# Expert stage: the store of finished rows and the gather of a token block tied to the up products

### What does this kernel compute?

```python
def expert_block(args):
    xb, e = args
    return (jax.nn.silu(xb @ w_gate[e]) * (xb @ w_up[e])) @ w_down[e]

yb = lax.map(expert_block, (buf.reshape(n_blocks, MOE_BLOCK, D), block_expert)).reshape(n_blocks * MOE_BLOCK, D)
return jnp.zeros_like(h).at[t_s].add(yb[pos] * w_s[:, None].astype(h.dtype))
```

### What does the change do?

ScalarE issues the store ahead of `act_turned`, behind a wait for the first half of the up products of its own step. GpSimd gets, ahead of the scatter and the gather of its loop, a wait on `e_u`. For a loop index `j` it wants `4 * (j - 1) + 1`, which is the first half of the up products of step `2j - 2`; the wait on `e_xt` that was there alone is for a block turned in step `2j - 5`.

```diff
                 nc.scalar.activation(esg, bank(0)[:, 0:256], ACT.Silu).then_inc(e_sg, 1)
+                if j >= 3 and j % 2:
+                    act.wait_ge(e_u, 2 * j + 1)
+                    store_block(act, (j - 3) // 2)
                 if j % 2 and j + 1 < NST:
                     act_turned((j + 1) // 2)
-                if j >= 3 and j % 2:
-                    store_block(act, (j - 3) // 2)
                 if j:
                     act_down(j - 1)
...
             for j in range(NGB):
                 if j >= 2:
                     pool.wait_ge(e_xt, j - 1)
+                    pool.wait_ge(e_u, 2 * 2 * (j - 1) + 1)
                 if j == 2:
                     pool.wait_ge(m_route, ROUTE_DST)
                 if j >= 4:
```

### Where does the old version spend its time?

One profiled execution on the slowest core, in us unless ns is written; L12 is line 12 of the kernel. 1 busy time (PEld: TensorE's weight loads), 2 busy tenths in 40 slices (PEclk: granted clock), 3 DMA queues, 4 the chain that ended last, 5 costly groups with the idle time before them and its releaser, 6 DMA issues.

```text
span 2518.4 us, 42315 instructions
## 1 busy us (share of the span) xinstructions
PE 2360.0 (94%) x16568; PEld 1602.4 (64%) x16568; DVE 1280.6 (51%) x2068; ACT 816.0 (32%) x1598; POOL 895.1 (36%) x816
## 2 busy tenths in 40 slices
PE   6999999999999999999899999999987999889994
PEld 3555787777777777776677767776464444444453
DVE  5337565666336566786959936885452111101115
ACT  3132223232222233325368632221142322222224
POOL 0001443443666656665845445661000000000003
PEclk9999999999999999999999999999998999999998
DMA  8231111112212212421201234433037556856436
GB/s 334 86 148 67 46 56 51 53 56 88 91 47 77 68 46 82 159 92 34 90 27 41 85 136 134 166 119 136 0 143 277 205 194 264 322 231 264 148 136 235
DMA packets 83546, 316.84 MB, mean 126 GB/s; under 512 B 10444, under 2 KB 37652, under 8 KB 59540
## 3 DMA queue, kind: packets, MB, share of 16 engines
q1 hardware_dynamic: 71252, 280.57, 30.4%
q0 software_dynamic: 8928, 22.03, 2.6%
q10 hardware_dynamic: 3168, 11.54, 1.1%
HBM read 711.76 MB, written 63.71 MB: 308 GB/s over the span
## 4 chain that ended last, share of the span: by engine, by line
PE 72%; DVE 9%; DMA 8%; ACT 4%; issue 3%; POOL 2%; SPq 1%; DVEq 0%; ACTq 0%; POOLq 0%
PE psum L836 24%; PE psum L1813 9%; PE psum L724 9%; PE psum L612 8%; DMA arena<-in_moe 7%; PE psum L1668 5%; PE psum L1797 4%; PE psum L1395 2%; ACT arena L2143 1%; PE psum L636 1%; PE psum L1283 1%; PE psum L1257 1%; POOL arena L2342 1%; PE psum L1610 1%; PE psum L1383 1%
## 5 line engine op out<-in xcount | busy, mean ns | idle before, releaser
L836 PE MATMUL psum<-arena 128*128 128x288 f32 x3360 | 863.6, 410 | 19.2 <-ACT cst L924 6.7
L836 PEld LDWEIGHTS psum<-arena 128*128 128x128 f32 x3360 | 623.1, 191 | 201.8 <-issue 19.4
L1813 PE MATMUL psum<-arena 128*32 128x256 f32 x5632 | 325.2, 387 | 26.3 <-DMA arena<-in_moe 24.9
L1813 PEld LDWEIGHTS psum<-arena 128*32 128x32 f32 x5632 | 179.5, 112 | 158.1 <-DMA arena<-in_moe 31.9
L724 PE MATMUL psum<-arena 128*128 128x288 f32 x896 | 217.4, 406 | 0.0
L612 PE MATMUL psum<-arena 128*128 128x384 f32 x624 | 207.7, 492 | 2.9 <-issue 2.9
L724 PEld LDWEIGHTS psum<-arena 128*128 128x128 f32 x896 | 170.2, 190 | 47.2
L2459 POOL DMA_INDIRECT y_raw<-arena,small x22 | 23.5, 1067 | 483.0 <-PE psum L1782 411.9
L2342 POOL TENSOR_TENSOR arena<-arena,cst 128x288 f32<-128x288 f32 (+1 forms) x204 | 178.8, 879 | 29.6 <-ACT arena L930 9.3
L2262 ACT ACTIVATE arena<-psum 32x512 f32<-32x512 f32 x174 | 102.3, 588 | 225.8 <-PE psum L1797 224.3
L612 PEld LDWEIGHTS psum<-arena 128*128 128x128 f32 x624 | 118.0, 191 | 89.1 <-issue 11.9
(11 more groups left out here) (610 smaller groups left out, 3405.5 us busy)
## 6 DMA issues: line engine op xcount, KB each, us to landing
arena<-in_moe SPq DMA_DIRECT2D x532, 1024.0 KB
arena<-in_gate SPq DMA_DIRECT2D x28, 1024.0 KB, 5.2
arena<-in_ada SPq DMA_DIRECT2D x12, 2048.0 KB, 9.6
gate_raw<-arena SPq DMA_DIRECT2D x128, 144.0 KB, 1.8
arena<-gate_raw SPq DMA_DIRECT2D x32, 576.0 KB, 4.0
y_rows<-arena ACTq DMA_DIRECT2D x22, 512.0 KB, 3.3
arena<-in_br SPq DMA_DIRECT2D x8, 1024.0 KB, 6.3
y_save<-arena SPq DMA_DIRECT2D x3, 2304.0 KB, 8.4
```

The lines of the kernel that those rows point to most:

```text
L836: last = nc.tensor.matmul(bank(6 + i % 2)[:, 0:NQ4], w[:, k, :], x[:, k, :], start=(k == 0), stop=(k == 3))
L1813: last = nc.tensor.matmul(bank(w)[o:o + 32, 0:256], x[:, a:a + 32], wset[i][:, 4096 * w + 512 * k + 256 * h:4096 * w + 512 * k + 256 * (h ...
```

### What were the times without the change?

| what | value |
|---|---|
| time, median of 3 runs (lowest, highest) | 2521.75 us (2517.28, 2522.55) |
| profiled execution, its own time | 2520.3 us |
| span of its profile | 2518.4 us |
| TensorE matmul busy, share of the span | 94% |
| ScalarE, VectorE, GpSimd busy | 32%, 51%, 36% |
| TensorE idle ahead of gate and up products (L1813), put down to expert weights | 24.9 us |
| VectorE product of the hidden values (L3139), mean of one | 421 ns |
| granted TensorE clock, mean | 0.983 |

### What did the forecast say?

The prediction took TensorE to set the pace of the expert stage. It summed 56 us of late transposes, less some 12 us of weight waits, with the store at zero, to +44 us: 2566 us, range 2540 to 2598.

### Did it help?

Run time went up by 2.1%.

The changed kernel took 2570.14 us (median of 4 runs, 2568.71 to 2572.85) against 2519.52 us for the kernel before in the same comparison: a ratio of 1.0206, with a 95% interval of 1.0189 to 1.0223. The profiled execution has a span of 2569.7 us, 51.3 us over that of before, and a mean granted TensorE clock of 0.974, where before had 0.983.

The account below looks back on a forecast made before the run.

Parts of the forecast that it names:

- The earlier store: ScalarE's store in the odd step: issued some 3 us sooner, nothing waits on it soon, counted as zero.
- The gather of a token block: GpSimd's gather: bears its delay, landing 5.6 us after issue with more than one full step until its block is turned.
- The chain scatter, `act_down`, Silu, product, transposes: Even steps, s from 2 to 19: held scatter makes the hidden transposes 3.1 us late, 18 times, 56 us.
- the same landing in every step: Scatter in the held even steps: lands 4.0 us later, applied to all 18 steps.
- Weights that load on during the pauses: Expert stage: next step's weights keep loading, taking back some 12 of the 24.9 us TensorE waits for weights.
- The other side: Scatter lands almost at once, spread transfers remove most weight waits: about 2502 us; chance of faster by over 0.2% 0.05.

### Why the change made it slower, and where the prediction held and missed

The change made the kernel 2.06% slower, 2570.14 against 2519.52 us. The main cause is the new wait on GpSimd, which holds not only the gather of a token block but also the scatter of the sample rows ahead of it. For GpSimd's loop index `j` it waits for the first half of the up products of step `2j - 2`. The scatter issued there is the one that ScalarE's `act_down`, the copy of finished results from PSUM to the buffer `yr` at the end of step `2j - 3`, waits for before it overwrites `yr`. So ScalarE stands still across the step border, and the Silu of the next step, which follows in its program, comes late; VectorE's product and TensorE's hidden transposes come late in turn. TensorE pauses in 16 even steps, 57.3 us in all. The kernel before, with the wait put ahead of that scatter alone, took 2578.45 us (ratio 1.0242, 1.0214 to 1.027). The changed kernel, with only the Silu taken from behind `act_down`, took 2514.33 us (ratio 0.9984, 0.9972 to 0.9997).

The Trainium skill, in "PSUM — Partial Sum Buffer", section "Engine vs sequencer instructions", says that ScalarE, VectorE and GpSimd work through strict first-in, first-out queues. The trace agrees: the Silu began 0.03 us after `act_down` ended (2097.50 + 2.39 to 2099.92). In the kernel before, where it waited only for its gate products, it began 3.72 us after its step; here that would have been 2086.69, some 13 us sooner.

Point by point:

- The earlier store on ScalarE's queue was counted as zero. That held: with the store alone moved the kernel took 2518.78 us (ratio 1.0014, 1.0000 to 1.0028).
- The gather of a token block was said to bear its delay. That held: with the wait ahead of the gather alone the time was 2518.46 us (ratio 1.0000, 0.9986 to 1.0013).
- The chain scatter, `act_down`, Silu, product, transposes was forecast for 18 even steps of 3.1 us each, 56 us, with 4.0 us for the landing of the scatter. The mechanism held, and the sum came out nearly so, 57.3 us, but not its parts: the same landing in every step is the step that failed, and that the sum agrees is luck. Ten pauses were 0.17 to 1.97 us (14.0 us in all), six were 6.60 to 8.10 us (43.3 us), and two steps had none, since TensorE was waiting for weights there (4.13 and 1.03 us) behind the point where the scatter is let go. The median of 4.0 us was that of landings between 2.3 and 10.1 us, with and without weight loads beside them. With the weight loads left out the scatter landed in 2.6 us (median, 4.0 at most), no pause was over 3.03 us, and the change still cost 39.45 us (2511.66 against 2472.21).
- Weights that load on during the pauses were to give back some 12 of the 24.9 us that TensorE waits for them ahead of gate and up products. There they gave 13.6, and ahead of the down products 2.2 of 8.6, 15.8 us in all.
- The clock was left out of the sum. TensorE's busy time rose by 11.2 us for the same instructions. In the step behind a pause of 6.60 us the granted clock was 0.72 and the products took 9.79 us instead of 7.11. This missing term accounts for the measured +50.6 us against the forecast of +44: with 1.3 us more of pauses and 3.8 us more from the weights the forecast's terms make 41.5 us, and the clock brings them to 52.7, 2.1 too many. So the forecast of 2566 us, 4 us from the measured 2570.14, was helped by the weights making up for a part of the clock, and by a time before that stood 2.2 us higher when it was made (2521.75 against 2519.52).

On the clock, the Trainium skill says in "TensorE: Matmul & The Clock Gate", Part 1, that the clock has two levels and drops to 1.2 GHz when TensorE has been idle. The trace agrees, with a granted clock of 0.50 in the last 2.80 us of that pause and of 1.00 one step later.

On the late landings, the Trainium skill says in "DMA: Bandwidth & Descriptors", section "Queues, rings and completion order", under the ordering of the queues of SyncE and ScalarE, that a semaphore increment lands only after the earlier writes of the same DMA engine, across its queues. This fits a scatter behind which `act_down` began only 8.26 us after the issue, while the DMA engines moved 417 GB/s, most of it weights (7.63 of 8.76 MB on SyncE's queue); whether it is the mechanism for a transfer issued by GpSimd, no run here shows.

The other side, a faster kernel near 2502 us by transfers spread away from the weight loads, did not come. With the wait ahead of the gather alone, idle time for weights ahead of gate and up products was 26.5 us, and with the store alone moved 29.0 us, where the kernel before had 24.9.

### What carries over to other kernels?

A wait put in front of a loop body holds everything behind it in that engine's program, so ask of each instruction that it delays, and not only of the one that it is meant for, who waits for it. Where a wait for a late transfer must stay, put the work that the busiest engine needs ahead of it in the waiting engine's program: that removed the whole loss here, with scatter and gather still held for the up products. A median landing time can hide two cases when bulk loads share the DMA engines, and a pause of TensorE should be priced with the slower clock that may follow.

### What did the hardware show that was not expected?

- Some pauses of TensorE of about 2 us were followed by a lower granted clock. In the changed kernel with the weight loads left out, six of the 18 pauses were followed by a slow step, the shortest of them 1.81 us; five of these steps, behind pauses of 1.81 to 2.01 us, took 1.7 us longer than the usual 12.01, and the one behind 3.03 us took 2.9 longer. A pause of 2.10 us passed without any slowing.
- Behind those five short pauses the clock fell only when TensorE was working again. It was 1.00 through each pause; behind the one of 1.86 us that ended at 2060.99 it was 0.50 from 2062.00 to 2065.00 and 1.00 from 2065.00 to 2069.90.
- A scatter by GpSimd took 2.1 to 4.0 us from issue to landing with no weight loads beside it, and 2.1 to 9.0 us with them.
